# First projection steps run row tile by row tile, with norms and weight splits in another order

### What is the reference?

```python
# end of layer 1's differential attention, and its FFN's first step
h_x = h_x + gm * rms_norm(yx, norm_g[l, 1])
fx = conv_ffn(modulate(rms_norm(h_x, norm_g[l, 2]), shf, scf), ffn_w_up[l], ...)
# end of layer 1's FFN, and the token mixer's first projection
h_x = h_x + gf * rms_norm(fx, norm_g[l, 3])
proj = rms_norm_2(x, norm_mix_g[l]) @ w_in
# end of the token mixer, and the MLP's first step
x = x + merged @ w_o
x = x + squared_relu_mlp(rms_norm_2(x, norm_mlp_g[l]), w_up[l], w_down[l])

def rms_norm(x, g):
    return x * lax.rsqrt(jnp.mean(x * x, axis=-1, keepdims=True) + EPS) * g
def modulate(xn, shift, scale):
    return xn * (1 + scale) + shift
def squared_relu_mlp(xn, w_up, w_down):
    return jnp.square(jax.nn.relu(xn @ w_up)) @ w_down
```

### Which lines change?

- The first step of the FFN and of the MLP becomes `step_tiles`: units 0 to 2 for tile 0, then for tile 1, then unit 3 for both. Each 512-wide matmul becomes two of 256 columns and each 256-wide one two of 128. Tile 1 is turned after unit 2 of tile 0.
- `prep` gives way to work by tile: ScalarE applies the first four feature blocks of a tile, VectorE the last four, and pairs of 128x256 are split.
- Both halves of y are gated before the first norm, and the norm's rows are scaled in halves; the second tile's norm on ScalarE falls in the middle of tile 0's preparation.
- The FFN's first two weight units are split before the rows are finished; the MLP's first three go early into the `first_unit` buffers, and its tile 0 is turned inside the last step of the projection before it.
- The mixer's gain is loaded as a row and multiplied in the norm, so its turned tiles are split straight from PSUM; its first step takes the order of `step_tiles`, and fewer matmuls keep the clock.

Long runs of removed lines, which stand in the listing above, are left out of the diff.

```diff
...
@@ -752,31 +752,54 @@
             turned_norms = [0]
-            def turn_normed(ahead, first, second):
-
-
-                halves = [open_group()]
+            def open_tiles():
                 turned_norms[0] += 1
...
+                tiles_half[0] = open_group()
+            tiles_half = [0]
+            def turn_tile(t):
                 for f in range(KD):
                     if f % 4 == 0:
-                        pe.wait_ge(xn_vec, n + 1 + f // 4)
-                    mm = turn(f // 4, 1, f)
-                    if f % 2:
+                        pe.wait_ge(xn_vec, 4 * turned_norms[0] - 3 + 2 * t + f // 4)
+                    mm = pe.transpose(ps[:, tiles_half[0] + 2 * t + f // 4, (f % 4) * P:(f % 4 + 1) * P], xn[:, t, f * P:(f + 1) * P], ident[:, :])
+                    if f % 4 == 3:
                         mm.then_inc(turned, 1)
+            def tile_of(o, t):
+                return o.rearrange("p (z n) -> p z n", z=2)[:, :, t * P:(t + 1) * P]
+            def step_tiles(low, early=0):
+                hb = open_group()
+                s = S.next()
+                for these, t in ((range(0, 3), 0), (range(0, 3), 1), (range(3, 4), 0), (range(3, 4), 1)):
+                    for j in these:
+                        if t == 0:
+                            pe.wait_ge(lo_done, s * SLOTS + (j + 1))
+                        pe.wait_ge(u_low, low + SLOTS * t + j + 1)
+                        unit_h, unit_l = first_unit(j) if j < early else (wh[:, j, :], wl[:, j, :])
+                        for k in range(2):
+                            f = 2 * j + k
+                            both, high = tile_of(uh[:, f, :], t), uh[:, f, t * P:(t + 1) * P]
+                            for m in range(4):
+                                o = slice(k * 512 + m * P, k * 512 + (m + 1) * P)
+                                sums = ps[:, hb + m, t * P:(t + 1) * P]
+                                if f:
+                                    pe.matmul(sums, unit_l[:, o], high, start=False, stop=False)
+                                mm = pe.matmul(tile_of(ps[:, hb + m, :], t), unit_h[:, o], both, start=f == 0 and t == 0, stop=f == KD - 1 and t == 1)
+                                if f == 0:
+                                    mm = pe.matmul(sums, unit_l[:, o], high, start=False, stop=False)
+                        if t:
+                            mm.then_inc(unit_used, 1)
+                        elif j == 2:
+                            turn_tile(1)
             def keep_clock(o, n):
@@ -1417,29 +1440,20 @@
                     turn_dy(LAST, range(0, 1))
                 elif k == 5:
                     turn_dy(LAST, range(1, 2))
-            turn_normed(5, 8, 3)
+            open_tiles()
+            keep_clock(ps[:, tiles_half[0] + 3, 384:TOK], 12)
+            turn_tile(0)
+            keep_clock(ps[:, tiles_half[0] + 3, 384:TOK], 5)
+            step_tiles(0)
             with pe.Fori(0, 5) as i:
                 S.enter(i, 2)
                 G.enter(i, 2)
-                step_features(fresh=True)
+                step_features()
                 step_features()
             S.leave(5)
             G.leave(5)
-            step_features()
             project(2, 6, half=True, apart=True)
...
+            open_tiles()
             def mix_first():
@@ -1447,12 +1461,12 @@
                 g = G.next()
                 half = 4 * (g % 2)
                 pe.wait_ge(emptied, g - 1)
-                s, low = S.next(), SLOTS * (turned_norms[0] - 1)
-                for t in range(2):
-                    for j in range(SLOTS):
+                s, low = S.next(), 2 * SLOTS
+                for units_of, t in ((range(0, 3), 0), (range(0, 3), 1), (range(3, 4), 0), (range(3, 4), 1)):
+                    for j in units_of:
                         if t == 0:
                             pe.wait_ge(lo_done, s * SLOTS + (j + 1))
-                        if j % 2 == 0:
+                        if j in (0, 2):
                             pe.wait_ge(u_low, low + 2 * t + j // 2 + 1)
                         unit_h, unit_l = first_unit(j) if j < 3 else (wh[:, j, :], wl[:, j, :])
                         for k in range(2):
@@ -1464,9 +1478,9 @@
                         elif j == 2:
                             turn_tile(1)
-            keep_clock(ps[:, tiles_half + 3, 384:TOK], 5)
+            keep_clock(ps[:, tiles_half[0] + 3, 384:TOK], 4)
             turn_tile(0)
-            keep_clock(ps[:, tiles_half + 3, 384:TOK], 12)
+            keep_clock(ps[:, tiles_half[0] + 3, 384:TOK], 4)
             mix_first()
@@ -1679,6 +1693,9 @@
                             mm.then_inc(unit_used, 1)
                         elif j == SLOTS - 1:
                             mm.then_inc(half_done, 1)
+                        if (c, j) == (1, 1):
+                            open_tiles()
+                            turn_tile(0)
             def turn_merged(t, half):
@@ -1710,14 +1727,15 @@
                     pe.wait_ge(mg_lo, 2)
             for _ in rows_by_tile(half, ctx_h, ctx_l, 4, False, True, rows_done, apart=True):
                 pass
-            turn_normed(0, 5, 3)
-            with pe.Fori(0, 4) as i:
+            step_tiles(3 * SLOTS, early=3)
+            with pe.Fori(0, 3) as i:
                 S.enter(i, 2)
                 G.enter(i, 2)
-                step_features(fresh=True)
                 step_features()
-            S.leave(4)
-            G.leave(4)
+                step_features()
+            S.leave(3)
+            G.leave(3)
+            step_features()
             project(2, 8, apart=True)
@@ -1857,24 +1875,41 @@
             rms_parts = [0]
-            def prep():
+            def tile_even(t, q):
+                act.wait_ge(turned, turned0[0] + 2 * t + 1)
+                for f in (2 * q, 2 * q + 1):
+                    T.mark(act.activation(normed[:, f, t * P:(t + 1) * P], tile_bank(tiles_half, t, f), ACT.Identity,
+                                          scale=acol[:, 0, f:f + 1], bias=shift(0, f)), act_own)
+            def pair_high(t, q):
+                if q > 1:
+                    halves[0] += 1
+                    act.wait_ge(u_half, halves[0])
+                T.settle()
+                cols = slice(t * P, (t + 1) * P)
+                T.mark(act.activation(uh[:, 2 * q:2 * q + 2, cols], normed[:, 2 * q:2 * q + 2, cols], ACT.Copy), u_high)
+            def tile_pairs(t, between=lambda: None):
+                for q in range(2):
+                    tile_even(t, q)
+                    pair_high(t, q)
+                between()
+                for q in range(2, 4):
+                    pair_high(t, q)
+            turned0 = [0]
+            def begin_tiles():
                 norms[0] += 1
                 act.wait_ge(acol_ready, norms[0])
...
+                turned0[0] = Q.base
+                Q.base += 4
+                return 4 * (par.next() % 2)
             def start_late(src, n, done, signal=emptied):
@@ -2143,15 +2178,11 @@
                 T.mark(act.activation(st[:, 4:5], st[:, 0:1], ACT.Sqrt, bias=epsc[:, 0:1]), act_evac)
                 act.wait_ge(half_done, projections[0])
                 square_half(ps[:, hb + 2, :], 0, y_squared)
-                wait_residual(0)
-                norm_first()
                 rows_full(1)
                 square_half(ps[:, hb + 3, :], 1, y_squared)
                 root_halves(act_evac)
-                split(units=range(0, 1))
-                for _ in norm_second():
-                    pass
-                split(units=range(1, 2))
+                wait_residual(0)
+                norm_first()
             def wait_residual(part):
                 act.wait_ge(h_ready, 3 * projections[0] - 2 + part)
@@ -2354,10 +2385,19 @@
                 root_values(range(h, h + 1))
             for h in range(2):
                 take_dy(LAST, range(h, h + 1))
+            split(units=range(0, 2))
             S.base += 2
             finish_rows()
             shift0[0] = 24
-            prep()
+            tiles_half = begin_tiles()
+            split(units=range(2, 3))
+            def second_rows():
+                for _ in norm_second():
+                    pass
+            tile_pairs(0, second_rows)
+            tile_pairs(1, lambda: split(units=range(3, 4)))
             first = par.now()
             with act.Fori(0, 5) as i:
                 for c, n in ((W, 2), (S, 2), (par, 2), (F, 2)):
@@ -2370,18 +2410,18 @@
             for c in (W, S, par, F):
                 c.leave(5)
             T.leave(5)
-            split(units=range(0, 3))
+            split(units=range(0, 2))
             start_late(lambda j: hid2[:, j, :], SEQ, 2, hid_ready)
-            split(units=range(3, 4))
+            split(units=range(2, 4))
             read_ffn(20, SEQ)
             project(lambda k: hid2[:, k, :], SEQ, 11, hid_ready)
             roots_next()
             shift0[0] = None
-            def split_first(units):
-
-
```

(195 more changed lines are left out.)

4 lines of the change are left out of this document (removed).

### What does the profiler show before the change?

The page is one execution under the profiler, slowest core; times in us unless marked ns, Lnnn a source line. Parts: engine busy times, 40 slices in busy tenths (PEclk is TensorE's granted clock), DMA queues, the critical chain, the costliest instruction groups (busy, mean ns, idle before and its releaser), DMA issues.

```text
span 1779.0 us, 25139 instructions
## 1 busy us (share of the span) xinstructions
PE 1746.6 (98%) x9243; PEld 1458.5 (82%) x9243; DVE 1189.8 (67%) x1574; ACT 855.7 (48%) x1247; POOL 85.3 (5%) x160
## 2 busy tenths in 40 slices
PE   7999999999999999999999999899999999999998
PEld 6778788787688888888888888788889987878887
DVE  4867767676377688644357667677775696776665
ACT  5334333342456433333345556677664646654454
POOL 3010001101000110000000000000001000000000
PEclk9999999999999999999999999999999999999999
DMA  9645545545265476432323222455656554547663
GB/s 330 231 142 157 168 146 177 159 141 168 90 240 189 125 231 186 129 99 82 118 88 102 83 72 84 151 175 185 198 176 205 161 163 143 187 143 215 188 193 126
DMA packets 155406, 282.38 MB, mean 159 GB/s; under 512 B 12924, under 2 KB 86772, under 8 KB 155185
## 3 DMA queue, kind: packets, MB, share of 16 engines
q1 hardware_dynamic: 138672, 223.69, 39.9%
q0 software_dynamic: 16640, 57.42, 11.0%
HBM read 276.83 MB, written 4.23 MB: 158 GB/s over the span
## 4 chain that ended last, share of the span: by engine, by line
PE 85%; DVE 6%; ACT 3%; issue 3%; DMA 1%; SPq 1%; DVEq 0%; ACTq 0%
PE ps L632 24%; PE ps L634 24%; PE ps L633 24%; PE ps L670 3%; DVE wl L2655 2%; PE ps L669 1%; PE ps L957 1%; ACT wh L1741 1%; PE ps L964 1%; PE ps L1264 1%; SPq L539 1%; DMA raw<-in_ffn_w_up 1%; PE ps L1243 1%; DVE arena L3172 1%; PE ps L914 1%
## 5 line engine op out<-in xcount | busy, mean ns | idle before, releaser
L2655 DVE TENSOR_TENSOR wl<-raw,wh 128x1024 fp32r<-128x1024 f32 (+1 forms) x381 | 444.1, 1180 | 317.4 <-ACT wh L1741 315.9
L1741 ACT ACTIVATE wh<-raw 128x1024 fp32r<-128x1024 f32 (+2 forms) x377 | 383.3, 1026 | 547.3 <-PE ps L634 486.5
L632 PE MATMUL ps<-wh,uh 128*128 128x512 f32 (+1 forms) x772 | 289.6, 375 | 1.2 <-ACT arena L2452 1.1
L633 PE MATMUL ps<-wl,uh 128*128 128x512 f32 (+1 forms) x772 | 282.2, 366 | 0.0
L634 PE MATMUL ps<-wh,ul 128*128 128x512 f32 (+1 forms) x772 | 282.2, 366 | 0.0
L632 PE MATMUL ps<-uh,wh 128*128 128x512 f32 (+2 forms) x752 | 262.5, 349 | 0.7 <-ACT arena L1908 0.7
L633 PE MATMUL ps<-ul,wh 128*128 128x512 f32 (+2 forms) x752 | 259.6, 345 | 0.0
L634 PE MATMUL ps<-uh,wl 128*128 128x512 f32 (+2 forms) x752 | 259.6, 345 | 0.0
L632 PE MATMUL ps<-wh,ah 128*128 128x512 f32 x584 | 229.4, 393 | 1.2 <-DVE al L2935 1.2
L634 PE MATMUL ps<-wh,al 128*128 128x512 f32 x584 | 227.4, 389 | 0.0
L633 PE MATMUL ps<-wl,ah 128*128 128x512 f32 x584 | 227.3, 389 | 0.0
(11 more groups left out here) (387 smaller groups left out, 2079.0 us busy)
## 6 DMA issues: line engine op xcount, KB each, us to landing
raw<-in_ffn_w_up SPq DMA_DIRECT2D x176, 256.0 KB
arena<-in_ada_w POOLq DMA_DIRECT2D x80, 512.0 KB, 4.3
raw<-in_w_in SPq DMA_DIRECT2D x60, 512.0 KB
raw<-in_ret_w_in SPq DMA_DIRECT2D x48, 512.0 KB
raw<-in_ffn_w_down SPq DMA_DIRECT2D x40, 512.0 KB
raw<-in_ret_w_out SPq DMA_DIRECT2D x32, 512.0 KB
raw<-in_w_up SPq DMA_DIRECT2D x32, 512.0 KB
raw<-in_w_down SPq DMA_DIRECT2D x32, 512.0 KB
```

Of the source, the lines that this page charges most:

```text
L632: pe.matmul(o, lh, rh, start=first, stop=False)
L633: pe.matmul(o, lh, rl, start=False, stop=False)
L1741: T.mark(act.activation(wh[:, j, 0:size], raw[:, j, 0:size], ACT.Copy), hi_done)
L2655: T.mark(vec.tensor_tensor(wl[:, j, 0:size], raw[:, j, 0:size], wh[:, j, 0:size], ALU.subtract), lo_done)
```

### How fast was the old version?

| | |
|---|---|
| time, median of 3 runs | 1782.68 us (1782.07 to 1782.8) |
| profiled execution | 1780.91 us, span 1779.0 us |
| TensorE busy | 1746.6 us, 98% |
| VectorE busy | 1189.8 us, 67% |
| ScalarE busy | 855.7 us, 48% |
| chain that ended last | TensorE 85%, VectorE 6%, ScalarE 3% |
| granted TensorE clock, mean | 0.997 |
| stretch 1118 to 1152 us (FFN's first step) | TensorE busy 29.09 of 34.00, clock 0.90 |
| stretch 1318 to 1352 us (mixer's first step) | TensorE busy 33.30 of 34.00, clock 1.00 |
| stretch 1580 to 1614 us (MLP's first step) | TensorE busy 31.95 of 34.00, clock 1.00 |

### Did it help?

About level: a run takes 0.29% more time than it did.

The changed kernel takes 1786.78 us (median of 14 runs, 1784.91 to 1791.87), the kernel before 1781.38 us (14 runs, 1780.6 to 1783.09): ratio 1.0029, 95% interval 1.0022 to 1.0036. It is slower by 5.4 us, and its runs spread more: 7.0 us from lowest to highest, where those of before spread by 2.5.

A forecast was written before the change was run, and what follows sets the result against it. TensorE was taken to set the end in all three joints, ScalarE and VectorE mattering only through when rows and weights are ready. FFN 0, MLP +1.7 and mixer -1.2 sum to +0.5 us: 1783.0 us, range 1778.5 to 1787.5.

The forecast's parts named there:

- The price of narrow matmuls: FFN's and MLP's first step: matmul floor 0.11 us, so a narrow pair takes 0.22 us, not 0.17; 3.3 us per step.
- FFN's joint: Start of the FFN's first step: 5.2 - 0.2 - 0.9 - 1.9 - 3.3 = -1.1 us, clock returns about 1.1: zero.
- tile 0's start: FFN's joint: tile 0 lets the first step start near 1133.4, 5.2 us earlier.
- the eight transposes inside the step: FFN's and MLP's first step: tile 1's eight transposes now lie inside it and cost 0.9 us.
- tile 1's wait: FFN's and MLP's first step: after the transposes TensorE waits about 1.9 us for tile 1's first pair.
- the clock term: FFN's joint: the clock, fallen before, is perhaps kept by shorter idle time and returns about 1.1 us.
- MLP's joint: Start of the MLP's first step: 4.4 - 0.9 - 1.9 - 3.3 = -1.7 us of gain, so 1.7 us slower.
- the step was to start 4.4 us earlier: MLP's joint: tile 0 lets the first step start near 1592.0, 4.4 us earlier.
- no clock term: MLP's joint: summed without the clock term that returns about 1.1 us in the FFN's.
- Mixer's joint: Mixer's first step: gain multiply leaves the chain, real work starts about 1.4 us earlier, 1.2 us survive tile 1's wait.
- The way to the faster side: 128-wide matmuls cost their columns alone, 0.06 us, no floor: about 2.6 us per step back, 1778 us; faster chance 0.22.

### Why it came out slower than forecast

The forecast was 1783.0 us, 0.5 us more than before, within a range of 1778.5 to 1787.5. The kernel took 1786.78 us against 1781.38: inside the range, near its upper end, but 5.4 us slower. **The main cause of the 5.4 us is the width of the new matmuls, which the forecast had in its sum; what it lacked is a fall of the clock inside both new steps and a late residual add.**

Running a row tile at a time halves the columns per stationary operand, and a matmul that brings a new 128x128 stationary operand took 0.115 us on average with 128 moving columns as with 256: a pair of 128 and 256 columns comes every 0.23 us, a pair of 256 and 512 every 0.347 to 0.353 us. The FFN's and the MLP's first step each grew from about 11.2 to 14.7 us. With nine steps of the kernel before issued in such narrow matmuls, and no order changed, it took 34.5 us more, about 3 of them from the clock; its seven narrow steps away from the joints took 3.5 us more each. With the low weights' product made once and wide, the changed kernel took 1780.47 us, 6.3 us less, and was level with the kernel before (0.9986 to 1.0004); about 1.6 of the 6.3 us are the clock, which fell at one joint less in the profiled execution. The Trainium skill ("TensorE: Matmul & The Clock Gate", section "LDWEIGHTS (loading the stationary operand)") puts the time of a load at its number of columns / 1.2 in ns, about 107 ns for 128 by that estimate; the loads of the narrow steps start every 0.11 to 0.12 us. The even spacing of the loads fits that they set the pace; no run took them away, so this reason is argued and not shown.

Point by point:

- **The price of narrow matmuls**: forecast 3.3 us per step (64 x 0.05 is 3.2), from transposes that came 0.11 us apart. Right; measured 3.4 to 3.6.
- **FFN's joint, forecast at zero**: tile 0's start (5.2 us earlier, once the 0.4 us from ahead of the change are taken off), the eight transposes inside the step and tile 1's wait (forecast 1.9, measured 1.92 us) were right. What failed is the clock term, which was to give back 1.1 us since the idle time before the step got shorter. It did give back about 1.6 us at the start of the step, but the clock fell again after the wait for tile 1, inside the step, granted 0.66 over 1143 to 1148 us, which took the 1.6 us away. The joint cost 1.8 us.
- **MLP's joint, forecast at +1.7 us**: measured +5.6, and here the sum failed, with two terms. First, the step was to start 4.4 us earlier; it started 2.3 earlier, counted from the mixer's second step. The change put the split of the MLP's first units, whose load lands at 1584.97, ahead of the residual add on VectorE; the add came 1.6 us late. With the splits moved behind the add, the joint was 1.4 us shorter. The 0.7 us that are left fit the mark behind tile 1's last residual add, for which the step waits although tile 0's first pair is ready 0.9 us before; that was not tried. Second, no clock term: the clock had stayed at 1.00 through this joint before, and the forecast kept it there; behind a wait of 1.68 us for tile 1 it fell to 0.71, which cost about 1.6 us. Seven identity matmuls in the wait for tile 1, at both joints, kept it up and took 3.1 us off the kernel.
- **Mixer's joint, forecast at -1.2 us**: measured -0.3 to -0.5. The first real matmul came 0.9 us earlier and not 1.4, and the wait for tile 1 grew from 0.41 to 0.75 us. The gain multiply left the chain after the turn but went into the norm, whose two halves take 1.41 us together, where the plain scaling of a whole tile took 0.75.
- **Not in the sum at all**: the FFN now splits two units, not three, ahead of the down projection's first rows; TensorE's wait there fell from 1.18 to 0.21 us, a gain of 1.0. Without this gain the median would lie at 1787.8, outside the range: that the range held is in part luck.
- **The way to the faster side**, narrow matmuls at the price of their columns and 1778 us, was ruled out.

With width, order and clock all mended the kernel took 1780.75 us, a ratio of 0.9994 to the kernel before, no better than the 0.9995 with the low product alone. The earlier start buys little, since tile 0's later units then wait for VectorE's splits, and tile 1 still waits for its own turn, norm and split.

### What carries over to other kernels?

Before splitting a step by row tile, count matmuls and not columns: where each matmul brings its own 4-byte stationary operand of 128 columns, one with 128 moving columns cost as much here as one with 256, so do in halves only the products that must be early and leave the others whole. On an engine that takes its work in the order of the program, put work that waits for a load behind work that the chain needs, and look up when the load lands. Fill a wait inside a step as one fills the wait before it: whether the clock falls behind a wait of 1.7 to 2.1 us changed from one execution to the next, so a trace in which it stayed up is no ground for leaving its fall out of a forecast.

### What had not been expected of the hardware

- The clock fell behind waits of 0.94, 1.07 and 1.92 us (FFN) and of 1.20, 1.19 and 1.68 us (MLP), each with busy time between them, while before one idle time of 2.05 us at the MLP left it at 1.00. That is no rule of several short waits against a long one: with nothing moved and only some steps issued in narrow matmuls, the clock fell to 0.50 behind the same single 2.05 us at the MLP. And at the FFN's joint in the kernel with later splits it stayed at 1.00 behind 1.92 us. That the changed kernel's times spread by 7.0 us fits this, and with the waits filled they spread by 2.4; whether it is all of it was not measured.
- Pairs of 256 and 512 columns at the same granted clock of 1.00 came 0.347 us apart in the FFN's first step and 0.353 in the MLP's, in one execution of the kernel before. Why was not tried.
